# Moving the data arrays of the 512-column matmuls to other distances from the weights, modulo 256 bytes

### What is the reference?

```python
def first_block(x, ...):
    n = rms_norm(h, g_mix)
    q, k, v, u, bg, cg, ga, gc = jnp.split(n @ w_in + b_in, SPLITS, axis=-1)
    ya = chunked_rel_attention(q, k, v, ...)
    yc = short_conv(u, bg, cg, conv_w, conv_b)
    m = sigmoid(ga) * (ya @ w_pa) + sigmoid(gc) * (yc @ w_pc)
    h = h + m @ w_o
    h = h + hier_moe(rms_norm(h, g_ffn), ...)      # 32 experts, top 2
    gate = sigmoid(rms_norm(h, g_ple) @ w_ple_gate + b_ple_gate)
    return h + gate * (p @ w_ple_proj)

def second_block(x, meta_tokens, ...):             # 16 meta tokens ahead of the 512
    for layer in range(2):                         # 0: pooling mixer, 1: sliding-window attention
        hs = hs + rms_norm(mix(rms_norm(hs)))
        hs = hs + rms_norm(swiglu(rms_norm(hs), w_gate_up, w_down))
    return hs[:, 16:]
```

### What was edited?

Seven groups of arrays are placed at other addresses. No instruction is added, taken away or reordered. The arrays, their new distance from the weights modulo 256 bytes (all were at 0), and the 512-column matmuls that stream them in the profile of before:

| array | what it holds | distance | matmuls |
|---|---|---|---|
| xhi, xlo | input of the first block's projections | 64 | 864 |
| yahi, yalo | attention output | 128 | 96 |
| ychi, yclo | convolution output | 32 | 96 |
| mhi, mlo | gated sum, ahead of w_o | 96 | 192 |
| n1hi, n1lo | second layer: attention output, then input of gate and up | 128 | 960 |
| g1hi, g1lo | second layer: input of down | 160 | 288 |
| qhi, qlo | second layer: input of the query projection | 224 | 192 |

`XR` moves by 256 bytes as a whole, which leaves the other arrays there at the same distance. `xhi` and `xlo` are also the stationary operand of the 192 matmuls of the value projection (line 543).

```diff
-    EA, EC, XR = EB + 49152, EB + 98304, EB + 147456
+    EA, EC, XR = EB + 49152, EB + 98304, EB + 147456 + 256
...
-    pl = Place(EC)
+    pl = Place(EC + 64)
     xhi = pl("xhi", [128, 8, S], F32R)
     xlo = pl("xlo", [128, 8, S], F32R)
+    pl.off += 64
     yahi = pl("yahi", [128, 4, S], F32R)
     yalo = pl("yalo", [128, 4, S], F32R)
-    pl = Place(XR)
+    pl = Place(XR + 32)
     ychi = pl("ychi", [128, 4, S], F32R)
     yclo = pl("yclo", [128, 4, S], F32R)
...
-    pl = Place(XR)
+    pl = Place(XR + 96)
     mhi = pl("mhi", [128, 8, S], F32R)
     mlo = pl("mlo", [128, 8, S], F32R)
...
-    n1hi = Place(like_weights(EA))("n1hi", [128, 8, S], F32R)
-    n1lo = Place(like_weights(EA + 32 * L))("n1lo", [128, 8, S], F32R)
-    g1hi = Place(like_weights(f_at))("g1hi", [128, 12, S], F32R)
-    g1lo = Place(like_weights(f_at + 48 * L))("g1lo", [128, 12, S], F32R)
+    n1hi = Place(like_weights(EA) + 128)("n1hi", [128, 8, S], F32R)
+    n1lo = Place(like_weights(EA + 32 * L) + 128)("n1lo", [128, 8, S], F32R)
+    g1hi = Place(like_weights(f_at) + 160)("g1hi", [128, 12, S], F32R)
+    g1lo = Place(like_weights(f_at + 48 * L) + 160)("g1lo", [128, 12, S], F32R)
...
-    pl.off = like_weights(pl.off + 32 * S)
+    pl.off = like_weights(pl.off + 32 * S) + 224
     osum = Place(pl.off)("osum", [128, 8, S])
     qhi = pl("qhi", [128, 8, S], F32R)
     qlo = pl("qlo", [128, 8, S], F32R)
```

More of the change, by code:

```diff
@@ L307, in like_weights @@
         return o + (EB - o) % 256
-    n1hi = Place(like_weights(EA))("n1hi", [128, 8, S], F32R)
-    n1lo = Place(like_weights(EA + 32 * L))("n1lo", [128, 8, S], F32R)
-    g1hi = Place(like_weights(f_at))("g1hi", [128, 12, S], F32R)
-    g1lo = Place(like_weights(f_at + 48 * L))("g1lo", [128, 12, S], F32R)
-    assert like_weights(EA + 32 * L) + 32 * S <= EA + 64 * L
-    assert like_weights(f_at + 48 * L) + 48 * S <= f_at + 96 * L
-    assert like_weights(f_at) + 48 * S <= f_at + 48 * L
+    n1hi = Place(like_weights(EA) + 128)("n1hi", [128, 8, S], F32R)
+    n1lo = Place(like_weights(EA + 32 * L) + 128)("n1lo", [128, 8, S], F32R)
+    g1hi = Place(like_weights(f_at) + 160)("g1hi", [128, 12, S], F32R)
+    g1lo = Place(like_weights(f_at + 48 * L) + 160)("g1lo", [128, 12, S], F32R)
+    assert like_weights(EA + 32 * L) + 128 + 32 * S <= EA + 64 * L
+    assert like_weights(f_at + 48 * L) + 160 + 48 * S <= f_at + 96 * L
+    assert like_weights(f_at) + 160 + 48 * S <= f_at + 48 * L
     ho = Place(EA)("ho", [128, 4, D])
```

### What did one profiled run look like?

How to read it: one execution, slowest core, us unless ns; L and a number is a source line. 1 busy time by engine, 2 the same in 40 slices (tenths; PEclk the granted TensorE clock), 3 DMA queues, 4 the chain that set the end, 5 groups by cost and what they waited for, 6 DMA issues and landing times.

```text
span 1948.2 us, 31374 instructions
## 1 busy us (share of the span) xinstructions
PE 1888.7 (97%) x13564; PEld 1565.8 (80%) x13564; DVE 917.8 (47%) x1611; ACT 637.3 (33%) x1187; POOL 139.8 (7%) x120
## 2 busy tenths in 40 slices
PE   7999999989999999999899999999999999999998
PEld 6866788866666666669789999999867898888898
DVE  5755434233333332247873322447866564423355
ACT  6344323121111011126432222234466543222242
POOL 0022000110000000000000000004222000000001
PEclk9999999999999999999899999999999999999999
DMA  5222242689999999963112232334321213332333
GB/s 190 87 76 76 84 170 96 263 349 429 429 429 430 428 428 428 428 273 99 54 46 87 87 100 83 90 108 142 109 66 55 85 47 108 94 110 82 104 124 115
DMA packets 57149, 345.16 MB, mean 177 GB/s; under 512 B 7168, under 2 KB 7808, under 8 KB 44976
## 3 DMA queue, kind: packets, MB, share of 16 engines
q1 hardware_dynamic: 53184, 334.15, 46.5%
q0 software_dynamic: 3504, 8.54, 1.3%
q10 hardware_dynamic: 320, 0.43, 0.1%
HBM read 343.09 MB, written 4.19 MB: 178 GB/s over the span
## 4 chain that ended last, share of the span: by engine, by line
PE 86%; DVE 7%; DMA 5%; ACT 1%; issue 1%; POOL 0%; DVEq 0%; SPq 0%; ACTq 0%; POOLq 0%
PE bank L487 57%; PE bank L703 9%; PE bank L727 6%; DMA e<-in_we 4%; PE bank L738 1%; PE bank L543 1%; PE bank L739 1%; PE bank L1137 1%; DVE wlo L1321 1%; PE bank L1084 1%; PE bank L920 1%; PE bank L690 1%; PE bank L1056 1%; PE bank L881 1%; PE bank L560 1%
## 5 line engine op out<-in xcount | busy, mean ns | idle before, releaser
L1321 DVE TENSOR_TENSOR wlo<-raw,whi 128x1024 fp32r<-128x1024 f32 x230 | 286.7, 1253 | 127.2 <-ACT whi L2322 123.5
L2322 ACT CAST whi<-raw 128x1024 fp32r<-128x1024 f32 x231 | 239.7, 1043 | 127.3 <-PE bank L487 110.3
L703 PE MATMUL bank<-e,xT 128*64 128x256 f32 x2048 | 234.7, 382 | 1.0 <-DVE xT L1594 1.0
L703 PEld LDWEIGHTS bank<-e,xT 128*64 128x64 f32 x2048 | 143.1, 137 | 80.4 <-issue 11.2
L487 PE MATMUL bank<-nhi,whi 128*128 128x272 f32 (+1 forms) x672 | 191.6, 285 | 1.1 <-DVE sl L1850 0.6
L487 PE MATMUL bank<-nhi,wlo 128*128 128x272 f32 (+1 forms) x672 | 191.2, 284 | 0.0
L487 PE MATMUL bank<-nlo,whi 128*128 128x272 f32 (+1 forms) x672 | 190.6, 284 | 0.0
L487 PE MATMUL bank<-n1hi,whi 128*128 128x512 f32 (+1 forms) x448 | 163.0, 364 | 0.0
L487 PE MATMUL bank<-n1lo,whi 128*128 128x512 f32 (+1 forms) x448 | 160.8, 359 | 0.0
L487 PE MATMUL bank<-n1hi,wlo 128*128 128x512 f32 (+1 forms) x448 | 160.7, 359 | 0.0
L487 PEld LDWEIGHTS bank<-nhi,whi 128*128 128x128 f32 x672 | 127.2, 189 | 2.0 <-DVE sl L1850 0.8
(11 more groups left out here) (397 smaller groups left out, 3768.4 us busy)
## 6 DMA issues: line engine op xcount, KB each, us to landing
e<-in_we SPq DMA_DIRECT2D x94, 2048.0 KB, 22.1
raw<-in_w_down SPq DMA_DIRECT2D x64, 512.0 KB, 3.6
raw<-in_w_gate SPq DMA_DIRECT2D x44, 512.0 KB, 3.5
raw<-in_w_up SPq DMA_DIRECT2D x44, 512.0 KB, 3.6
raw<-in_w_q SPq DMA_DIRECT2D x12, 512.0 KB, 4.4
B<-in_rel POOLq DMA_DIRECT2D x8, 512.0 KB, 4.8
raw<-in_w_gc SPq DMA_DIRECT2D x8, 512.0 KB, 3.6
raw<-in_w_ga SPq DMA_DIRECT2D x8, 512.0 KB, 4.2
```

Of the source, the lines that this page charges most:

```text
L703: p = e.matmul(b[64 * hf:64 * hf + 64, 0:256], x[:, k, :], W[:, k, 256 * hf:256 * hf + 256], start=(k == 0), stop=(k == 7))
L1321: e.tensor_tensor(wlo[wslot(u)][:], raw[u % NRAW][:], whi[wslot(u)][:].bitcast(F32), ALU.subtract).then_inc(*hit("dve_low", ("lo", u)))
L2322: e.copy(whi[wslot(u)][:], raw[u % NRAW][:]).then_inc(*hit("act_high", ("hi", u)))
```

### What were the times without the change?

| | |
|---|---|
| time, median of 3 runs | 1949.47 us (1947.47 to 1952.47) |
| profiled execution: its time, its span | 1950.33 us, 1948.2 us |
| TensorE matmul busy | 1888.7 us, 97% of the span, 13,564 matmuls |
| TensorE weight load busy | 1565.8 us, 80% |
| VectorE, ScalarE, GpSimd busy | 917.8 us, 637.3 us, 139.8 us |
| chain that ended last | PE 86%, DVE 7%, DMA 5%; line 487 alone 57% |
| mean granted clock of TensorE | 0.992 of 2.4 GHz |

### What was expected?

The prediction took TensorE to bound the kernel, with intervals between 512-column matmuls reaching the end almost one for one. Its terms for the distances and the value projection came together to about +2 us: 1951.5 us, range 1945 to 1963.

### What happened to the run time?

New time over old: 1.0043, so close to no change.

The kernel after takes 1957.07 us (median, 1955.67 to 1960.7) against 1949.47 us before: a ratio of 1.0043, 95% interval 1.0027 to 1.0059. It is 7.6 us slower.

A forecast was written before the change was run, and what follows sets the result against it.

The forecast's parts named there:

- likeliest case: Whole kernel: time within 0.3% of before, chance 0.54; the point forecast was 1951.5 us.
- TensorE is the bound, and an interval reaches the end almost one for one: Whole kernel: TensorE busy 97% of the span, so changed intervals between 512-column matmuls of moved arrays reach the end.
- Distances in steps of 64 bytes are nearly free, -2 to +1.6 ns: 1,920 matmuls at distances 64 or 128: +0.5 to +1.5 ns each, +1 to +3 us.
- The two witnesses for that step: Expert mask matmuls, 231.7 ns at 0, 233.3 at 192; first feed-forward layer's 256-column matmul, 280 ns against the second's 282.
- The distances 32, 96, 160 and 224 are like the others, under +1 us: 768 matmuls at these distances: no row has such a distance, so the same price was taken, under +1 us.
- The value projection loses at most 1 us: Value projection, using the first array as weights 192 times: worth at most 1 us.
- The other side: Weight loads and data reads collide: +5 ns for 2,690 matmuls, 1963 us; slower by over 0.3% had chance 0.33.
- the rival at its upper end: The same collision of weight loads and data reads, whose 1963 us is the top of the range; chance of slower 0.33.

### Why the prediction held in its range and missed in its likeliest case

The main cause of the 7.6 us: a 512-column matmul whose data lie 32, 96, 128 or 160 bytes from its weights, modulo 256, starts the next one about 6 to 8 ns later than at distance 0 (n1 at 128: 233.3 ns against 226.7), and n1 and g1, read in the last 450 us of the kernel, carry that to its end. It is the distance and no address: with weights and data both 128 higher the interval was 226.7 ns again, and with the weights alone 128 higher, the data back at their old residue, it was 233.3 ns and the kernel took 1965.9 us.

- **TensorE is the bound, and an interval reaches the end almost one for one: right in the second layer, wrong in the first block.** TensorE's busy time grew by 8.1 us and the span by 6.7 us, with the chain at 87% PE. From n1's first 512-column matmul to the end of g1 the second layer took 455.3 us against 448.4. But the longer intervals of x, ya, yc and m made the expert stage begin 2.3 us later, and it ended at the same 869.1 us; this stage is fed by DMA, at 428 GB/s before and after. How much it takes up is not the same each time: with other distances for the same arrays it began 5.1 us later than before and ended 4.7 us later. No run shows what decides that.
- **Distances in steps of 64 bytes are nearly free, -2 to +1.6 ns: wrong, and this is the step that failed.** Of the distances in steps of 64, 64 costs x 2.6 ns by thirty starts (229.3 against 226.7) and 1.0 ns in the mean over its stage, but 128 costs n1 6.6 ns by thirty starts and 6.3 in the mean (227.2 to 233.5). The step put +1 to +3 us on the 1,920 matmuls at 64 and 128; n1 alone, 960 of them, lost 960 x 6.3 ns = 6.0 us.
- **The two witnesses for that step were poor.** One was the mask of the expert stage, 231.7 ns at distance 0 and 233.3 at 192. Its interval was already 5 ns above the 226.7 of the arrays in question, for a cause that no run here shows, so it could not tell what leaving 226.7 costs. The other was a 256-column matmul, 280 ns with mixed distances against 282. The runs show that 256 columns behave otherwise: g1's 256-column matmuls became faster at 160 (120.5 to 118.7 ns) while its 512-column ones became slower (226.7 to 234.3).
- **The distances 32, 96, 160 and 224 are like the others, under +1 us: mis-sized.** No row had such a distance. In the mean 160 costs g1 7.6 ns, 96 costs m 6.0 and 32 costs yc 6.4 (226.6 to 233.0), about as much as 128; g1 alone is 288 x 7.6 ns = 2.2 us. The query array q, at 224, lost 4.0 ns (234.5 to 238.5), in a stage with clock dips; m, put at 224 in another run, lost 5.4 (228.7 to 234.1).
- **The value projection loses at most 1 us: wrong in sign.** With its stationary operand at 64 its matmuls start every 114.2 ns instead of 120.7, which gives 192 x 6.5 ns = 1.2 us back. With x alone at 64 the kernel took 1949.4 us: its loss and this gain cancel.
- **The other side, +5 ns on each of some 2,690 matmuls and 1963 us: the price is what happened, at a smaller total; the collision of loads and reads that it names is not shown.** Four to eight ns came on most arrays, x at 64 was spared most of it, the 256-column matmuls gave 2 to 3 us back, and what the first block lost was gone at the end of the expert stage. Hence 1957.07, inside 1945 to 1963, but 0.43% above before, where the likeliest case was a change within 0.3%. That the time fell inside the range is owed to the rival at its upper end and in part to luck, as nothing in the forecast had the expert stage take up a loss.

Why the distance should matter at all: the load of the next weights runs beside the stream, 0.19 us of each 0.23 us interval, so two reads run at once. The Trainium skill, page "TensorE: Matmul & The Clock Gate", section "Step-by-step: what each phase is for", says that TensorE has two independent SBUF read ports, one for the stream and one for the weights: "Loading the next tile's weights doesn't steal SBUF read bandwidth from the running matmul." By that rule the distance would change nothing. The measurement differs: with the weights in the same place, moving only the data by 128 bytes was worth 12.7 us. A collision of the two reads would explain it, but it is only argued: with the low weights alone 128 away, not only the interval beside their load was long (232.5 ns) but also the one that used them (234 ns), beside which weights at distance 0 were loaded.

### What carries over to other kernels?

Where matmuls of 512 columns run back to back, each with a new 128-column load of weights, place streamed data and weights at the same residue modulo 256: it is worth 6.6 of 233 ns here, against a distance of 128. Ahead of a stage that waits for DMA such a gain may not reach the end: 2.3 us were gone behind the expert stage here. Do not carry the rule over to other shapes; at 256 columns a distance was no loss and in two stages a gain, so read the starts of that very shape. And a witness row counts only if it sits at the same floor as the rows that it speaks for.

### What did the runs show of the hardware that was not expected?

- The gain at 256 columns: the value projection went from 120.7 to 114.2 ns per matmul with the stationary operand 64 bytes from the streamed one, and g1's 256-column matmuls went from 120.5 to 116.0 ns at 192.
- Expert buffers 128 bytes higher: the DMA-fed stage moved 425 to 426 GB/s instead of 428 to 429 and took 4.5 to 4.8 us longer, in both runs that had them there. Other buffers moved with them, and no run moved them alone; the lower rate by itself is about 3 us by estimate.
- With x alone moved, ya and yc at distance 0 started every 228.8 ns in the mean instead of 226.6, though n1, g1 and m kept theirs. Their tiles alternate with those of x, and both lay 256 bytes further on, as m did, which kept its interval too. Why theirs grew is open.
